# The first token group's output projection as seven products of block sums

### What does this kernel compute?

```python
mix = jnp.concatenate([rg_out, ch_out], axis=-1) @ p['w_out']   # (B, L, 2048) @ (2048, 2048)
x = x + gate1 * mix
h2 = _rmsnorm(x, p['norm2_g']) * (1.0 + scale2) + shift2
ff = jnp.square(jax.nn.relu(h2 @ p['w_ff1'])) @ p['w_ff2']
x = x + gate2 * ff
```

### Which lines change?

Group 0's output projection takes the MLP's scheme. Its eight weight blocks become a line of their own (`ostream`), run by the functions that run the MLP's: the first block by four plain block products of 16 matmuls over 384 tokens, and each of the seven others by seven products of 8 matmuls over 384 tokens. VectorE makes the sums of weight blocks for each block of 256 columns, and four sums of token blocks once (`o_sum`), from `gy` and `cho`. Two PSUM banks are opened by one matmul each over all 384 columns, which ScalarE then rewrites. The `w_out` blocks of both groups are limited to 6 of the ring's 8 units; the sums lie in memory that `xB` uses later, so that the loads of `xB`'s last six rows wait for the end of group 0. Group 1's projection keeps its form.

```diff
@@ -102,7 +102,7 @@
                     left[u] = step[1]
             while n < len(self.order):
                 w = width(self.order[n])
-                limit = NUNIT_FF if self.order[n][0] in ("ff1", "ff2") and self.order[n] not in WIDE else NUNIT
+                limit = NUNIT_FF if self.order[n][0] in ("out", "ff1", "ff2") and self.order[n] not in WIDE else NUNIT
                 full = {u for _, us in live for u in us}
                 starts = ([head] if head + w <= limit else [0]) + list(range(limit - w + 1))
                 fits = [q for q in starts if not full & set(range(q, q + w))]
...
@@ -276,6 +276,8 @@
     h2s = {"T1": at(X16 + 8192, [128, 8, HALF], BF16, "h2S"),
            "T2": at(R5, [128, 8, HALF], BF16, "h2S"),
            "T4": at(RING + NUNIT_FF * UNIT, [128, 8, HALF], BF16, "h2S")}
+    osums = {nm: at(HT + i * 6144, [128, 8, HALF], BF16, "oS") for i, nm in enumerate(("T1", "T2", "T4"))}
+    sqg = at(X16 + 12288, [128, HALF], F32, "sqg")
     rest = at(X16 + 14336, [128, HALF], F32, "rest")
     sqf = at(RING + NUNIT_FF * UNIT + 6144, [128, 512], F32, "sqf")
     sql = [at(XA + 6144 + i * 2048, [128, 512], F32, "sql") for i in range(2)]
...
@@ -432,7 +435,8 @@
         stream += [("f2", g, s, q) for q in range(8 if n < 7 else 5)]
         if n < 7:
             stream += [("f1", *slabs[n + 1], q) for q in range(1, 8)]
-    place = {x: j for j, x in enumerate(stream)}
+    ostream = [("o", 0, 3, n) for n in range(8)]
+    place = {x: j for line in (ostream, stream) for j, x in enumerate(line)}
     TAIL = (5, 6, 7)
     STAT0 = ("f1", 1, 0, 1)
     Y0_AT = {("f1", 1, 0, 3): (8, 9), ("f1", 1, 0, 4): (10, 11), ("f1", 1, 0, 5): (12, 13), ("f1", 1, 0, 6): (14, 15),
...
@@ -444,11 +448,20 @@
                ("f1", 1, 1, 3), ("f1", 1, 1, 4), ("f1", 1, 1, 5), ("f1", 1, 1, 6))
 
     def plain(x):
-        return x[0] == "f1" and x[2:] == (0, 0) or x == ("f2", 1, 3, 0)
+        return x[0] == "f1" and x[2:] == (0, 0) or x in (("f2", 1, 3, 0), ostream[0])
+
+    def line_of(x):
+        return ostream if x[0] == "o" else stream
+
+    def pair_of(x):
+        return ORD[x[3]] if x[0] == "o" else x[3]
+
+    def stat_of(x):
+        return "x0" if x[0] == "o" else x[1]
 
     def xrow(g, f, o_, n_):
 
-        if g == 0 or f >= 8:
+        if g != 1 or f >= 8:
             return xA[:, f, o_:o_ + n_]
         r, a = 2 * f + o_ // HALF, o_ % HALF
         assert a + n_ <= HALF
...
@@ -496,6 +511,11 @@
 
     def bop(x, nm, k):
 
+        if x[0] == "o":
+            if nm in ("T1", "T2", "T4"):
+                return osums[nm][:, k, :]
+            i, t = (0, 1) if nm == "T3" else (int(nm[0]) - 1, int(nm[1]) - 1)
+            return (gy, cho)[i][:, k, t * HALF:(t + 1) * HALF]
         if x[0] == "f1":
             if nm in ("T1", "T2", "T4"):
                 return h2s[nm][:, k, :]
...
 
-        n = 4 * x[3] + ("11", "22", "21", "12").index(tile)
+        n = 4 * x[3] + (("12", "11", "22", "21") if x == ostream[0] else ("11", "22", "21", "12")).index(tile)
         t = int(tile[1]) - 1
+        if x[0] == "o":
+            return n, 2 * pair_of(x) + int(tile[0]) - 1, t * HALF, HALF, (x, tile), (sqf, sqg)
         return n, 2 * x[3] + int(tile[0]) - 1, t * HALF, HALF, (x, tile), (sqf,) if x[1] == 0 else sql
 
     def gate_cols(g, o_, n_):
...
 
         E.wait_ge(uout.h, uout.at(7))
-        for g in range(2):
-            for n_i, i_ in enumerate(ORD):
-                w = take(("out", g, i_))
-                for js in range(2):
-                    f = 2 * i_ + js
...
         def rows(x, an, bn, b, first):
             for k in range(8):
                 i = E.matmul(ps(b, HALF), lhsT=aop(x, an)[:, k, :], rhs=bop(x, bn, k), start=first and k == 0, stop=k == 7,
...
@@ -828,6 +828,8 @@
                 E.wait_ge(asum.h, asum.at(last_f1(x), nm))
             if x[0] == "f1" and x[2:] == (0, 1):
                 E.wait_ge(hsum.h, hsum.at(x[1], nm))
+            if x[0] == "o" and x[3] == 1:
+                E.wait_ge(osum.h, osum.at(nm))
 
         def begin(x):
             take(key_of(x))
...
@@ -873,13 +875,19 @@
             w = take(key_of(x))
             if x[0] == "f1":
                 E.wait_ge(h2_done.h, h2_done.at(x[1], 15, 1 if x[1] == 0 else 0))
-            order = ("12", "22", "11", "21") if x[0] == "f1" else ("11", "21", "22", "12")
+            order = ("11", "21", "22", "12") if x[0] == "f2" else ("12", "22", "11", "21")
             for n, tile in enumerate(order):
                 js, t = int(tile[0]) - 1, int(tile[1]) - 1
                 b = open_bank(bank_of(x, tile), x, tile)
                 for c in range(16):
                     if x[0] == "f1":
                         rhs = h2[x[1]][c][:, t * HALF:(t + 1) * HALF]
+                    elif x[0] == "o":
+                        rhs = (gy, cho)[c // 8][:, c % 8, t * HALF:(t + 1) * HALF]
+                        if n == 0 and c == 8:
+                            for ti in range(2):
+                                sb, su = bk.of("s", 7, ti)
+                                E.wait_ge(bk.free[sb], su)
                     else:
                         rhs = a_raw[a_index(x, c // 2)][:, c % 2, t * HALF:(t + 1) * HALF]
                         if c == 14 and n % 2 == 0:
@@ -892,13 +900,37 @@
                     stat_tile("x1", 0, 7)
                     stat_tile("x1", 1, 1)
 
+                if n == 0 and x[:2] == ("f1", 0) or n == 1 and x[0] == "o":
                     for o_ in (2, 4):
                         e = open_bank(o_ + 1, x, "columns", o_)
-                        E.matmul(ps(e, HALF), lhsT=w[:, 0, 0:128], rhs=h2[0][0][:, 0:HALF], start=True, stop=True).then_inc(bk.full[e], 1)
+                        E.matmul(ps(e, HALF), lhsT=w[:, 0, 0:128], rhs=(gy if x[0] == "o" else h2all[0])[:, 0, 0:HALF], start=True,
+                                 stop=True).then_inc(bk.full[e], 1)
                 if n == 1:
                     begin(nxt)
             leave_at_bank(key_of(x), b)
             begin_rest(nxt)
+
+        for x in ostream:
+            if plain(x):
+                quad_plain(x)
+            else:
+                quad(x)
+        for g in (1,):
+            for n_i, i_ in enumerate(ORD):
+                w = take(("out", g, i_))
+                for js in range(2):
+                    f = 2 * i_ + js
+                    for ti, (o_, n_) in enumerate(TILES):
+                        a = g * GRP + o_
+                        b = open_bank(None, "o", g, f, ti)
+                        for c in range(16):
+                            i = E.matmul(ps(b, n_), lhsT=w[:, c, js * 128:(js + 1) * 128],
+                                         rhs=(gy if c < 8 else cho)[:, c % 8, a:a + n_], start=c == 0, stop=c == 15)
+                        i.then_inc(bk.full[b], 1)
+                        if g == 1 and n_i + js + ti == 0:
+                            stat_tile("x0", 0)
+                            stat_tile("x0", 1)
+                leave_at_bank(("out", g, i_), b)
 
         for x in stream:
             if plain(x):
...
@@ -1253,6 +1276,38 @@
                     E.wait_ge(ss_done.h, ss_done.at("y", g, n - len(sqb)))
                 E.activation(out=sqb[n % len(sqb)][:, 0:n_], in_=x_, func=AF.Square).then_inc(sq2_done.h, sq2_done.up("y", g, n))
 
+        for x in ostream:
+            p, nxt = before(x), next_quad(x)
+            if plain(x):
+                for o_ in (2, 4):
+                    b = await_bank(x, "columns", o_)
+                    E.activation(out=ps(b, HALF), in_=ps(b, HALF), func=AF.Identity).then_inc(bk.free[b], 1)
+                stat_y("x0", *stat_order(x, "12"))
+                copy_bank(nxt, "11", "21", "P1")
+                for tile in ("22", "11", "21"):
+                    stat_y("x0", *stat_order(x, tile))
+                copy_rest(nxt)
+                continue
+            copy_bank(x, "21", "12", "P6")
+            if not plain(p):
+                stat_y("x0", *stat_order(p, "12"))
+            if nxt:
+                copy_bank(nxt, "11", "21", "P1")
+            copy_bank(x, "12", "22", "P5")
+            for tile in ("11", "22", "21"):
+                stat_y("x0", *stat_order(x, tile))
+            if nxt:
+                copy_rest(nxt)
+        stat_y("x0", *stat_order(ostream[-1], "12"))
+        for g in (1,):
+            for n_i, i_ in enumerate(ORD):
+                for js in range(2):
...
@@ -1755,13 +1789,16 @@
         def to_tokens(x, tile):
 
             g, s, q = x[1:]
-            f, o_ = 2 * q + int(tile[0]) - 1, (int(tile[1]) - 1) * HALF
+            v = 2 if x[0] == "o" else 5
+            f, o_ = 2 * pair_of(x) + int(tile[0]) - 1, (int(tile[1]) - 1) * HALF
             parts = gate_cols(g, o_, HALF)
+            if x[0] == "o":
+                E.wait_ge(xr_in[0][f], 16)
             if s == 0 and g == 1:
                 E.wait_ge(xr_in[1][f], 48 if f < 8 else 32)
             if s == 0 and g == 0:
...
@@ -1815,6 +1852,84 @@
```

(115 more changed lines are left out.)

### Where does the old version spend its time?

One profiled execution on the slowest core, in us unless ns is written; L12 is line 12 of the kernel. 1 busy time (PEld: TensorE's weight loads), 2 busy tenths in 40 slices (PEclk: granted clock), 3 DMA queues, 4 the chain that ended last, 5 costly groups with the idle time before them and its releaser, 6 DMA issues.

```text
span 2016.8 us, 37666 instructions; the slowest of 8 cores (2007.8 to 2016.8 us)
## 1 busy us (share of the span) xinstructions
PE 1911.9 (95%) x12718; PEld 1171.3 (58%) x12784; DVE 1355.3 (67%) x2270; ACT 856.3 (42%) x1493; POOL 127.0 (6%) x243
## 2 busy tenths in 40 slices
PE   6676999999999999999999999999999999999997
PEld 5553445555484565666666666665556666666666
DVE  2454999997603347887667666669777676666676
ACT  3236987887311121352342342444442432432533
POOL 0001100100010000000000000000000000000000
PEclk9886999999999999999999999999999999999999
DMA  9999896786697987666666666668787866666674
GB/s 230 253 207 147 145 148 112 115 137 113 107 177 145 231 174 163 118 116 118 113 121 113 123 110 122 112 125 158 141 169 164 164 127 121 114 117 116 115 136 137
DMA packets 56700, 286.04 MB, mean 142 GB/s; under 512 B 5952, under 2 KB 16320, under 8 KB 30144
## 3 DMA queue, kind: packets, MB, share of 16 engines
q0 software_dynamic: 34416, 224.15, 65.0%
q1 hardware_dynamic: 22096, 59.48, 8.7%
HBM read 488.85 MB, written 18.89 MB: 252 GB/s over the span
## 4 chain that ended last, share of the span: by engine, by line
PE 83%; DVE 6%; DMA 6%; issue 3%; ACT 2%; DVEq 0%; ACTq 0%; SPq 0%; POOL 0%; POOLq 0%
PE ps L817 52%; PE ps L556 11%; PE ps L806 8%; PE ps L693 4%; PE ps L614 2%; DMA xso<-x_own 2%; DMA w_ada<-w_ada 2%; PE ps L889 2%; DVE oxc L1403 1%; DMA w_ff<-w_ff 1%; DMA xso<-x_oth 1%; PE ps L574 1%; PE ps L684 1%; PE ps L919 1%; DVE OMH L1436 1%
## 5 line engine op out<-in xcount | busy, mean ns | idle before, releaser
L1222 ACT ACTIVATE ps<-ps 128x384 f32<-128x384 f32 x366 | 173.9, 475 | 496.6 <-PE ps L817 496.1
L817 PE MATMUL ps<-h2T,w_ff 128*128 128x384 bf16 x1488 | 263.8, 326 | 2.0 <-DMA w_ff<-w_ff 1.2
L817 PE MATMUL ps<-aT,w_ff 128*128 128x384 bf16 x1408 | 249.2, 326 | 2.2 <-DMA w_ff<-w_ff 2.2
L817 PEld LDWEIGHTS ps<-h2T,w_ff 128*128 128x128 bf16 x1488 | 145.2, 98 | 99.3 <-issue 3.7
L817 PEld LDWEIGHTS ps<-aT,w_ff 128*128 128x128 bf16 x1408 | 137.5, 98 | 93.9 <-issue 3.4
L1778 DVE SCALAR_TENSOR_TENSOR xA<-ps,modT,xA 128x384 f32<-128x384 f32 (+2 forms) x244 | 119.0, 509 | 97.9 <-PE ps L817 50.5
L817 PE MATMUL ps<-h2S,wS 128*128 128x384 bf16 x992 | 181.5, 326 | 0.0
L817 PE MATMUL ps<-aS,wS 128*128 128x384 bf16 x960 | 175.6, 326 | 0.0
L1205 ACT ACTIVATE aT<-ps 128x384 bf16<-128x384 f32 x256 | 124.6, 489 | 39.0 <-DVE ps L1746 26.7
L1753 DVE TENSOR_TENSOR ps<-ps,rest 128x384 f32<-128x384 f32 x124 | 70.0, 566 | 104.9 <-PE ps L817 70.9
L1930 POOL DMA_DIRECT2D w_ff<-w_ff x128 | 67.9, 530 | 1117.4 <-PE ps L817 1013.1
(11 more groups left out here) (201 smaller groups left out, 3021.4 us busy)
## 6 DMA issues: line engine op xcount, KB each, us to landing
w_ff<-w_ff POOLq DMA_DIRECT2D x128, 1024.0 KB, 9.3
w_ada<-w_ada POOLq DMA_DIRECT2D x48, 1024.0 KB, 14.6
w_out<-w_out POOLq DMA_DIRECT2D x16, 1024.0 KB, 13.0
xso<-x_own SPq DMA_DIRECT2D x6, 2048.0 KB, 19.9
xso<-x_oth SPq DMA_DIRECT2D x4, 2048.0 KB, 25.4
xA<-x_res SPq DMA_DIRECT2D x16, 384.0 KB, 17.3
xB<-x_res SPq DMA_DIRECT2D x16, 384.0 KB, 26.3
x1s<-xB SPq DMA_DIRECT2D x16, 384.0 KB, 5.1
```

The lines of the kernel that those rows point to most:

```text
L817: i = E.matmul(ps(b, HALF), lhsT=aop(x, an)[:, k, :], rhs=bop(x, bn, k), start=first and k == 0, stop=k == 7, skip_group_check=not first)
L1222: i = E.activation(out=ps(b, HALF), in_=ps(bank_of(x, frm), HALF), func=AF.Identity)
```

### How long did it take before?

| what | value |
|---|---|
| time, median of 3 runs | 2018.06 us (2016.73 to 2078.24) |
| profiled execution, its own time | 2018.4 us |
| span of its slowest core | 2016.8 us (cores 2007.8 to 2016.8) |
| TensorE busy | 1911.9 us, 95% of the span |
| VectorE busy | 1355.3 us, 67% |
| ScalarE busy | 856.3 us, 42% |
| chain that ended last | TensorE 83%, VectorE 6%, DMA 6% |
| granted TensorE clock, mean of a core | 0.978 to 0.982 |

### What was predicted before the run?

TensorE was taken to bound the output projection: 2018.1 us, less 8.7 for removed matmuls, plus 2.3 for VectorE's late start and 3 for loads, gave 2014.7 us, with 2008.5 to 2022 in 8 of 10 cases.

### Did it help?

Change in run time: -0.24%.

| | before | after |
|---|---|---|
| median | 2017.47 us | 2012.45 us |
| ratio, with its 95% interval | | 0.9976 (0.9966 to 0.9985) |
| profiled execution: span of the slowest core | 2016.8 us | 2008.4 us |
| TensorE, VectorE, ScalarE busy on it | 1911.9, 1355.3, 856.3 us | 1913.5, 1387.9, 867.2 us |

0.24% of 2017.5 us is 4.8 us (3.0 to 6.9). The forecast was 2014.7 us, 3.4 us under the time known then. The median of before comes from more runs here than ahead of the prediction.

The account below looks back on a forecast made before the run.

Parts of the forecast that it names:

- The step on the removed matmuls: In group 0's output projection, bound by TensorE, 458 matmuls replace 512; removing 54 at 0.161 us saves 8.7 us.
- the step that VectorE keeps pace: In group 0's projection VectorE keeps up once the line runs, as in the MLP's like stage (34.31 of 40 us busy).
- The step on VectorE's late start: At the projection's start, sums for TensorE's third kind of product are ready at 663.7 us, wanted at 661.4: 2.3 us wait.
- The step on the loads: In group 0, with 6 ring units, some five weight loads are exposed by at worst 1.3 us each; counted as 3 us.
- the forecast of slower: Full DMA engines stretch five weight landings to about 15.4 us, costing 18 us, ending near 2030 us; over 2% slower 0.02.

### Why was the prediction right?

**What decided the time.** Group 0's projection has 458 matmuls in place of 512. At the 0.1625 us that a matmul of 384 columns takes in a stretch without gaps (1.46 us for eight in the timeline, 1.30 from one start to the next), 54 fewer are 8.8 us. TensorE bounds this stage, and the stages behind it took no longer than before (84.5 to 84.7 us for group 1's projection, 1195.6 to 1198.3 from there to the end, before 84.5 and 1196.2 to 1199.7), so what is left of these 8.8 us appears in the end time. With 56 matmuls put back, one product made twice in each of seven blocks, the stage took 87.4 us on the mean of eight cores in place of 80.3. Of the gain 4.9 us were given back in the stage itself, and 3.9 us remain (84.2 to 80.3 us). The measured ratio of 0.9976 is 4.8 us, with an interval from 3.0 to 6.9, where the forecast was a gain of 3.4.

**Where the 4.9 us went.** 3.1 us are the weight loads: with the ring at 8 units for these blocks in place of 6, so that it holds four blocks and not three, the stage took 77.1 us in place of 80.3, and the waits for `w_out`, 1.8 to 3.3 us on the eight cores, 2.5 on the mean, were gone; on two cores a lower granted clock behind the wait had added to them (TensorE was busy in the stage for 76.9 and 76.8 us there, 75.1 to 75.3 on the other six). Two waits at the start make the rest: 1.4 us for VectorE's last `cho` tile, where there had been 0.9, and 0.9 us for ScalarE's copy into a bank. Some 0.4 us are left. A wait is listed from the end of the matmul before it, 0.16 us after the next one could have started (1.46 and 1.30 us for eight), so one wait more accounts for about 0.2 of them; the rest is not placed.

**The step on the removed matmuls** (54 fewer, 8.7 us, TensorE bound) held. So did the step that VectorE keeps pace: from 697 to 728 us TensorE was busy for 31.00 of 31 us with VectorE at 27.73.

**The step on VectorE's late start** (a wait of 2.3 us before the third kind of product) named the wrong wait. VectorE did begin on the sums 4.5 us after TensorE's first matmul, but the token sums of 3072 elements took 1.75 us and not 2.0, the two gated tiles (in four pieces) 1.39 and not 1.8, and TensorE itself was 1.4 us late, because its first tile now covers tokens 384 to 767, which lie in two chunks of `cho` that VectorE finishes one after the other, where the first tile before needed one. The sum was ready at 660.3 us and wanted at 661.0. Other waits, 1.4 and 0.9 us, came in its place; as 0.9 us had been there before, the change costs 1.4 us at the start.

**The step on the loads** (five loads exposed by up to 1.3 us each, counted as 3 us) had the size right and the shape wrong. It took every block to have 11.7 us to land and to need 13.0. One or two loads were exposed, by up to 2.4 us. The worst is the fourth block's: it can be issued only when the first block is done (661.8 us on core 0), and TensorE wanted it 13.3 us later, while it took 15.5. The sixth block was wanted 11.1 us after its issue and cost 1.25 us on that core. From 697 us on no load was late; by then the rows of `xA` and `xB` had passed and the DMA share was 0.64. Two conditions are needed together. With one block more of lead the waits were gone at an unchanged DMA share of 1.01 to 1.02; with three blocks of lead but `xB`'s rows held back until group 0's end they were gone on seven cores and 0.7 us on the eighth. The Trainium skill says (Trainium Kernel Development and Optimization, Key Constraints) that DMAs issued from SyncE's and GpSimd's queues run on the same 16 DMA engines and interleave. The trace agrees: the rows go out from SyncE and the weights from GpSimd, and weight loads issued from 655 to 697 us landed in 12.3 us on the median with the rows under way, in 9.5 with them held back (core 0).

**What the forecast of slower feared** (landings stretched so far that 18 us are lost) did not come. The fourth block did take 15.5 us until its first matmul, but it alone: where the DMA engines were full, the `w_out` loads took 12.3 us on the median, against 13.5 in the same stretch before (core 0), and the lead of the later blocks was enough.

**How much was luck.** The main term, the matmuls, was right for the reason given. Of the 5.3 us that were to be given back, 4.9 were, but the 2.3 us for the token sums were nothing, and 1.4 us of waits that the prediction does not name stood in for them; the 3 us for the loads were set by judgement below the 6.5 us of the worst case, and the 3.1 us measured include a fall of the clock that no step counted. So the sum is closer than its parts. The stated range, 2008.5 to 2022 us, would also have held a change of nothing.

**What stays open.** The profiled execution of the changed kernel reached the gate stage, ahead of everything that was altered, up to 4.2 us earlier than that of before. It is taken as scatter, as the start of the projection lies anywhere from 639.8 to 651.8 us on the cores of the profiled executions, and the program ahead of it is the same in all of them but for when the `w_out` blocks load; it was not tried by itself. Neither was a kernel without the two waits at the start. With the 56 matmuls put back the stage was 3.2 us longer than before, yet the whole kernel was not slower (ratio 0.9993, 0.9972 to 1.0015). So the times do not rule out that the change also gained a few microseconds outside the stage, and no run shows where.

### What carries over to other kernels?

Seven products for eight pay by the count of matmuls when TensorE is the bound, as far as no later wait takes the gain back; here 4.9 of 8.8 us were given back near the start of the line, where sums, copies and weight blocks all come at once. Count the lead of the loads separately for the first few blocks, at the landing time of that stretch and not of the whole run: here three blocks of lead were enough from the seventh block on and cost 3.1 us at the fourth and sixth. Holding other traffic back to free the DMA engines moves it to a later stage; here the stores behind it delayed the MLP's first squares, and the time was that of the kernel before (ratio 1.0003).

### What did the runs show of the hardware?

A short wait can cost more than itself, by the clock. On core 5 of the changed kernel TensorE waited 2.2 us for weights, and then its granted clock fell (windows of core 5: us, busy times, and third from the end the clock, mean of the window):

```profile
643.00:672.00 29.00, 25.36 (x155) 14.73 (x152) 24.32 (x40) 7.69 (x18) 1.54 (x3) 1.00 0.91 217
672.90:677.00 4.10, 4.10 (x16) 2.04 (x17) 3.54 (x7) 0.47 (x1) 0.00 (x0) 0.62 1.03 205
...
680.00:690.00 10.00, 10.00 (x63) 6.00 (x62) 9.04 (x19) 3.80 (x9) 0.53 (x1) 1.00 1.01 248
```

```profile
674.45 2.77 PE L817 MATMUL ps<-oS,wS 128*128 128x384 bf16 x8
```

Eight matmuls took 2.77 us, where 1.46 is usual. A clock of 1.00 is 2.4 GHz and 0.50 is 1.2 GHz, the lower of the two levels, so a mean of 0.62 says that most of these 4.1 us ran at 1.2 GHz. The wait cost 2.2 us, and the slower matmuls another 1.7 (76.9 us busy in the stage for 75.2). Core 5 has the longest group 0 of the eight, 81.8 us, with waits (2.8 us for weights) shorter than core 0's (3.3 us, 80.7 us). Core 7 did the same after a wait of 2.1 us: eight matmuls took 2.51 us and the next eight 2.14, and its group 0 81.0 us. Other cores waited as long and kept their clock: core 1 for 2.3 us (79.5 us), core 2 for 2.4, core 0 for 2.1. With the eighth product put back cores 4 and 7 lost it after waits of 2.3 and 2.4 us: sixteen matmuls took 4.44 us on both, 2.76 on core 0, and their stages 89.4 and 89.3 us, where core 0's took 87.2. With `xB`'s rows held back it was the three cores that waited 6.9 to 10.2 us in the MLP. On the cores of all five profiled executions the granted clock fell nowhere else between 640 and 1985 us. So each fall came with a wait (2.1 to 10.2 us), but not each such wait brought one; what decides between them is not shown. The loss by the weight loads is thus partly a loss of clock on single cores, and the slowest core sets the time.
